# A middle state in place of a block of scores: second prompt block of a RetNet and HGRN2 step on one core

## The chip, the core and the metric

The kernel runs on one core of a Trainium2 chip. The metric is the device time of one launch in microseconds (us). A core has four compute engines that run their own instruction streams and meet at semaphores: TensorE (PE in the profile, its weight loads PEld), VectorE (DVE), ScalarE (ACT) and GpSimd (POOL). SyncE (SP) issues the loads from device memory.

## The reference, cut to what matters

One decoder layer works on 256 prompt tokens and 8 sample tokens. A combined projection `h @ w_in` feeds two recurrences side by side, with 8 heads each; their outputs are normed, gated, projected, merged and followed by a SwiGLU feed-forward part. For the prompt the state starts at zero.

Retention, per head (key width 128, value width 256, decay gamma):

    o_n = sum_{m<=n} gamma^(n-m) (q_n . k_m) v_m
    S_end = sum_m gamma^(255-m) k_m v_m^T

HGRN2, per head (key width 128, value width 128, one forget gate per key channel and token):

    S_t = diag(f_t) S_{t-1} + (1-f_t) i_t^T        o_t = S_t^T q_t

The reference goes through both in chunks, with a state carried from chunk to chunk. Outputs are the tokens and the end states.

## The kernel before, in words

Everything is kept transposed: features on the 128 partitions, the 264 tokens (256 prompt, 8 sample) along the free axis. Weights are fp32 and arrive in chunks of 512 x 256 (512 KB) in a ring of four slots. For each chunk ACT rounds the weights to a high part (`split_hi`, line 466), DVE subtracts to get the low part (`split_lo`, line 776), and PE does 24 matmuls with 264 columns: high x high, high x low, low x high (`use_chunk`, lines 1199 to 1201). The ring keeps ACT and DVE up to four chunks ahead of PE: a new chunk is split once PE has used the one that held its slot.

A head takes 20 chunks, numbered 0 to 19: forget gate and query (0 to 3), rotary query and key (4 to 7), values (8 to 11), HGRN2 values and gate (12 to 15), retention gate (16 to 19). Between them PE runs `attend(i, h)` for the chunks 13 to 16, 18 and 19, which holds the attention of that head:

- 13: transposes of keys and values, and the retention scores. `p4[:, 0:256]` holds the scores of keys of block 1 against all 256 queries, `p4[:, 256:384]` those of block 2 against its own queries (lines 1272 and 1273). DVE multiplies by the decay mask (lines 924 and 925).
- 14: rank-one updates of the 8 sample states (`sample_updates`, line 1238), on a 32-row part of the array each.
- 15: retention output, transposed, for two halves e of the value width: block 1's values with 256 columns of scores, then block 2's with 128 (lines 1292 and 1294). Then the end state from both blocks (line 1299), which ACT copies out (line 596).
- 16: transposes of HGRN2 values and keys (line 1226; the keys are `kbar`, made by POOL), then HGRN2 scores: the two diagonals (line 1312), the block of the second half against the first (line 1314, keys `k_top`), and seven doubling levels inside a block (line 1319).
- 18: the updates of the sample states of HGRN2.
- 19: HGRN2 output (lines 1331 and 1332), its end state from both blocks (line 1334), and the sample queries against their states (line 1344).

These matmuls are in full fp32, which the hardware runs as two passes; the profile counts each pass. The first chunk of the next head is followed by `tail(0)`: three transposes of the sample outputs `o_rows` (line 1250), which ACT has copied to SBUF (line 623).

POOL builds, from the forget gates, the running products `run_f`, `run_g`, the level operands `k_lev`, `q_lev`, and at the end `k_top` and `kbar` (function `levels`, lines 722 to 752). Its instructions run one after the other, with a semaphore `products` that PE waits for at 16.

Head 0 is written apart. Its stages 13 to 16 of `attend` come one chunk later (`stage_of`), and its chunks 16 to 19 write the same two PSUM banks `pA` as before, while its values were collected in another pair. Its POOL work starts later in the head's course, since all norms and constants come first. Heads 1 to 7 are a hardware loop. Then come the merge, the output projection and the feed-forward part, with the same `use_chunk`.

The order of the work is written out by hand per engine; the waits are semaphore counts. An engine executes strictly in its own order.

## Time and profile before

| | before |
|---|---|
| median of 3 runs | 1765.07 us (1764.93 to 1765.18) |
| the profiled execution's own time | 1764.0 us |
| its span from first to last instruction | 1762.2 us |
| mean granted TensorE clock, share of full | 0.997 |
| DVE, ACT, POOL busy | 1078.5, 767.2, 260.4 us |

The page of the profile shows each engine's busy time; the waits view lists what ended each idle stretch of an engine; the timeline gives instructions in order of time, where pieces of equal instructions are merged and the start of the next instruction tells more of PE's pace than a modelled duration.

### The profile page before, as it was taken

What the parts mean: (1) busy time and instruction counts of PE and PEld (TensorE: products, weight loads), DVE (VectorE), ACT (ScalarE), POOL (GpSimd) and SP (SyncE); (2) the same over time, 40 slices, a digit from 0 to 9 for tenths busy, and PEclk for the clock granted to TensorE, in tenths of its full rate; (3) what the DMA queues carried; (4) which work ended last, traced back from release to release, by engine and by line L of the source; (5) the groups of instructions that cost most, each with busy time, mean ns of one, the idle gap of its engine ahead of it and who ended that gap; (6) DMA issues with size and microseconds to landing.
All of it is one profiled execution on the core that took longest, in us unless ns stands there. A gap on an engine that the chain in (4) does not pass through costs nothing.

```text
span 1762.2 us, 37768 instructions
## 1 busy us (share of the span) xinstructions
PE 1744.0 (99%) x14580; PEld 1725.4 (98%) x14580; DVE 1078.5 (61%) x1291; ACT 767.2 (44%) x917; POOL 260.4 (15%) x378
## 2 busy tenths in 40 slices
PE   9999999999999999999999999999999999999997
PEld 9899999999999999999999999999999999999997
DVE  7776776766767755555566655555555555545444
ACT  7354454454554643443443444443444434333332
POOL 0561642733715000000000000000000000000000
PEclk9999999999999999999999999999999999999999
DMA  9666666676666555555566565565555655555553
GB/s 312 182 210 197 195 204 203 182 215 190 206 202 188 181 179 184 185 181 183 183 206 205 173 194 180 179 185 183 180 179 178 190 180 183 183 183 180 188 183 110
DMA packets 390329, 334.11 MB, mean 190 GB/s; under 512 B 12672, under 2 KB 387840, under 8 KB 390272
## 3 DMA queue, kind: packets, MB, share of 16 engines
q1 hardware_dynamic: 370112, 318.58, 58.6%
q10 hardware_dynamic: 20160, 14.72, 2.7%
q8 instruction: 42, 0.69, 0.2%
q14 instruction: 15, 0.12, 0.0%
HBM read 316.93 MB, written 16.32 MB: 189 GB/s over the span
## 4 chain that ended last, share of the span: by engine, by line
PE 97%; POOL 2%; DVE 1%; DMA 0%; SPq 0%; issue 0%; ACT 0%; DVEq 0%
PE pA L1199 15%; PE pA L1201 15%; PE pA L1200 15%; PE pB L1199 13%; PE pB L1201 13%; PE pB L1200 13%; PE p L1199 3%; PE p L1201 3%; PE p L1200 3%; PE p L1319 1%; PE p L1344 1%; PE p L1226 0%; DMA raw<-in_w_in 0%; PE p L1238 0%; PE p L1299 0%; PE p L1292 0%
## 5 line engine op out<-in xcount | busy, mean ns | idle before, releaser
L776 DVE TENSOR_TENSOR lo<-raw,hi 128x1024 fp32r<-128x1024 f32 x567 | 711.5, 1259 | 556.7 <-ACT hi L466 550.5
L466 ACT CAST hi<-raw 128x1024 fp32r<-128x1024 f32 x567 | 593.9, 1048 | 739.5 <-PE pA L1201 358.5
L1199 PE MATMUL pA<-h_hi,hi 128*128 128x264 f32 x1688 | 484.4, 287 | 0.4 <-DVE lo L776 0.4
L1200 PE MATMUL pA<-h_lo,hi 128*128 128x264 f32 x1688 | 478.0, 283 | 0.0
L1201 PE MATMUL pA<-h_hi,lo 128*128 128x264 f32 x1688 | 478.0, 283 | 0.0
L1199 PE MATMUL pB<-h_hi,hi 128*128 128x264 f32 x1472 | 419.2, 285 | 0.5 <-DVE lo L776 0.5
L1201 PE MATMUL pB<-h_hi,lo 128*128 128x264 f32 x1472 | 416.7, 283 | 0.0
L1200 PE MATMUL pB<-h_lo,hi 128*128 128x264 f32 x1472 | 416.7, 283 | 0.0
L1199 PEld LDWEIGHTS pA<-h_hi,hi 128*128 128x128 f32 x1688 | 317.6, 188 | 6.3 <-issue 5.4
L1200 PEld LDWEIGHTS pA<-h_lo,hi 128*128 128x128 f32 x1688 | 317.6, 188 | 0.2
L1201 PEld LDWEIGHTS pA<-h_hi,lo 128*128 128x128 f32 x1688 | 317.5, 188 | 0.0
L1199 PEld LDWEIGHTS pB<-h_hi,hi 128*128 128x128 f32 x1472 | 276.8, 188 | 1.8 <-DVE lo L776 0.7
L1200 PEld LDWEIGHTS pB<-h_lo,hi 128*128 128x128 f32 x1472 | 276.8, 188 | 0.0
L1201 PEld LDWEIGHTS pB<-h_hi,lo 128*128 128x128 f32 x1472 | 276.7, 188 | 0.0
L762 POOL TENSOR_TENSOR x<-x,vec 128x528 f32<-128x528 f32 x8 | 12.2, 1523 | 1186.4 <-DVE sq L1173 1159.0
L1199 PE MATMUL pB<-hid_hi,hi 128*128 128x264 f32 x352 | 99.8, 284 | 0.0
L1199 PE MATMUL pA<-hid_hi,hi 128*128 128x264 f32 x352 | 99.7, 283 | 0.0
L1201 PE MATMUL pB<-hid_hi,lo 128*128 128x264 f32 x352 | 99.6, 283 | 0.0
L1200 PE MATMUL pB<-hid_lo,hi 128*128 128x264 f32 x352 | 99.6, 283 | 0.0
L1200 PE MATMUL pA<-hid_lo,hi 128*128 128x264 f32 x352 | 99.6, 283 | 0.0
L1201 PE MATMUL pA<-hid_hi,lo 128*128 128x264 f32 x352 | 99.5, 283 | 0.0
L1199 PE MATMUL p<-ro_hi,hi 128*128 128x264 f32 x256 | 72.6, 284 | 0.0
(267 smaller groups left out, 2361.7 us busy)
## 6 DMA issues: line engine op xcount, KB each, us to landing
raw<-in_w_fin SPq DMA_DIRECT2D x176, 512.0 KB, 3.5
raw<-in_w_in SPq DMA_DIRECT2D x128, 512.0 KB, 3.7
raw<-in_w_in SPq DMA_DIRECT2D x190, 256.0 KB, 3.4
raw<-in_w_fout SPq DMA_DIRECT2D x88, 512.0 KB, 4.3
raw<-in_w_ret SPq DMA_DIRECT2D x32, 512.0 KB, 4.5
raw<-in_w_out SPq DMA_DIRECT2D x32, 512.0 KB, 4.5
S_ret<-in_s_ret SPq DMA_DIRECT2D x32, 256.0 KB, 3.8
out_ret_s<-S_ret ACTq DMA_DIRECT2D x8, 1024.0 KB, 4.9
```

What stands on the lines that cost most here:

```text
L466: copy(hi[s], raw[s]).then_inc(hi_done, 1)
L762: tt(x2[:, 2 * g:2 * g + 2, :], x2[:, 2 * g:2 * g + 2, :], vec[:, V_FINAL + 2 * g:V_FINAL + 2 * g + 2].rearrange("p (k a) -> p k a", a=1). ...
L776: tt(lo[s], raw[s], hi[s].bitcast(F32), ALU.subtract).then_inc(split_done, 1)
L1199: mm(outs[t][:, ::-1], w_hi, a_hi[:, kt, ::-1], start=(kt == 0), stop=False)
L1200: mm(outs[t][:, ::-1], w_hi, a_lo[:, kt, ::-1], start=False, stop=False)
L1201: last = mm(outs[t][:, ::-1], w_lo, a_hi[:, kt, ::-1], start=False, stop=(kt == CK * n - 1))
L1319: last = mm(p56[:, n // 4, (n % 4) * P:(n % 4) * P + P], k_lev[n][:], q_lev[n][:], start=True, stop=True)
L1344: last = mm(p7[32 * g:32 * g + 32, 0, cols], rows[:, 32 * b:32 * b + 32], state[:, b, :], start=(r == 0), stop=(r == 1), tile_position=(0, ...
```

## The change: what it does

Second-block queries no longer meet first-block keys. In retention, PE makes the state after block 1 (`S_mid`, keys already decayed to the end of block 2) in stage 14, in the idle bank `pA`; ACT copies it to SBUF. DVE makes `q_carry`, the second block's queries times gamma^(n-127) with n counted inside the block, which undoes the decay that is too much. The output of block 2 is its own scores with its own values, plus `S_mid` with `q_carry`. The end state is block 2's part plus `S_mid`, added by DVE instead of copied by ACT. In HGRN2 the operand `k_top` and the block of scores with it go away: PE makes the middle state in stage 18 in `pB`, ACT copies it (`hg_mid`), the query operand `q_lev[7]` meets it in stage 19, and the end state is `hg_mid` times the second block's total forget factor plus block 2's part, on DVE. POOL loses two products. The mask table shrinks to one 128 x 128 block per head and its space takes the `carry` factors. Two buffers of 1024 and 512 bytes per partition are new.

New waits: PE at 15 for `S_mid` and `q_carry`, PE at 19 for `hg_mid`; ACT's two DMAs of end states now wait for DVE; in head 0, PE's chunk 16 waits until `S_mid` is copied out of `pA`; the next head's chunk 4 waits for `hg_end_done`.

```diff
@@ ACT
...
-                        act.wait_ge(p7_full, h * N7 + (SF2 + 1))
-                        act.wait_ge(prompt_out_ret, h * 16 + 16)
-                        copy(ret_stage[:], p7[:, 0, 0:RV]).then_inc(p7_free, 1)
                         act.wait_ge(p7_free, h * N7 + (SF2 + 2))
...
+                    elif step == 14:
+
+                        act.wait_ge(ret_mid_full, h + 1)
+                        copy(S_mid[:], pA[:, 0, 0:RV]).then_inc(ret_mid_done, 1)
+                    elif i == 18:
+
+                        act.wait_ge(hg_mid_full, h + 1)
+                        copy(hg_mid[:], pB[:, 0, 0:HV]).then_inc(hg_mid_done, 1)
...
-                        copy(ohT[:, 0:NP], p4[:, 0, 0:NP])
-                        copy(hg_stage[:], p4[:, 0, 256:384]).then_inc(p4_free, 1)
-                        act.wait_ge(p4_free, h * N4 + (OH5 + 2))
+                        copy(ohT[:, 0:NP], p4[:, 0, 0:NP]).then_inc(p4_free, 1)
+                        act.wait_ge(hg_end_done, h + 1)
...
@@ POOL
-                tt(k_top, hkey[:, 0:P], run_g[:, 0:P], ALU.mult).then_inc(products, 1)
+                tt(kbar[:, 0:P], hkey[:, 0:P], run_g[:, 0:P], ALU.mult).then_inc(products, 1)
                 count[0] += 2
-                step(tt(run_g[:, 0:P], run_g[:, 0:P], run_f[:, NP - 1:NP].broadcast_to([P, P]), ALU.mult))
-                tt(kbar[:, 0:P], hkey[:, 0:P], run_g[:, 0:P], ALU.mult).then_inc(products, 1)
-                count[0] += 1
                 step(tt(kbar[:, P:NP][:, ::-1], hkey[:, P:NP], run_g[:, P:NP], ALU.mult))
...
@@ DVE
-                        tt(ret_scores[:, 0:NP], p4[:, 0, 0:NP], cst[:, bass.ds(h * NP + K_MASK, NP)], ALU.mult)
-                        tt(ret_scores[:, NP:384], p4[:, 0, NP:384], cst[:, bass.ds(h * NP + K_MASK, P)], ALU.mult
-                           ).then_inc(p4_free, 1)
+                        tt(ret_scores[:, 0:NP].rearrange("p (b n) -> p b n", b=2),
...
+                           ALU.mult).then_inc(p4_free, 1)
+                        tt(q_carry, qk[:, 0, P:NP], cst[:, bass.ds(h * P + K_CARRY, P)], ALU.mult).then_inc(carried, 1)
...
+                        dve.wait_ge(p7_full, h * N7 + (SF2 + 1))
+                        dve.wait_ge(ret_mid_done, h + 1)
+                        dve.wait_ge(prompt_out_ret, h * 16 + 16)
+                        tt(ret_stage[:], p7[:, 0, 0:RV], S_mid[:], ALU.add).then_inc(p7_free, 1)
...
-                        nc.vector.tensor_copy(hg_scores[:, 1, :], p4[:, 0, 256:384]).then_inc(p4_free, 1)
+                        dve.sem_inc(p4_free, 1)
...
+                        dve.wait_ge(hg_end_full, h + 1)
+                        dve.wait_ge(prompt_out_hg, h * 16 + 16)
+                        stt(hg_stage[:], hg_mid[:], run_f[:, NP - 1:NP], pB[:, 1, 0:HV], ALU.mult, ALU.add
+                            ).then_inc(hg_end_done, 1)
...
@@ PE, attend
-                    mm(p4[:, 0, 0:NP], qk[:, 1, 0:P], qk[:, 0, 0:NP], start=True, stop=True)
-                    mm(p4[:, 0, NP:384], qk[:, 1, P:NP], qk[:, 0, P:NP], start=True, stop=True).then_inc(p4_full, 1)
+                    for b in range(2):
+                        last = mm(p4[:, 0, b * P:b * P + P], qk[:, 1, b * P:b * P + P], qk[:, 0, b * P:b * P + P],
+                                  start=True, stop=True)
+                    last.then_inc(p4_full, 1)
...
+                    pe.wait_ge(a_free, h * 3 + 3)
+                    mm(pA[:, 0, 0:RV], kd_nat[:, 0, :], v_nat[:, 0, :], start=True, stop=True).then_inc(ret_mid_full, 1)
...
+                    pe.wait_ge(ret_mid_done, h + 1)
+                    pe.wait_ge(carried, h + 1)
...
+                        for b in range(2):
+                            mm(p4[:, 0, e * 256 + b * P:e * 256 + b * P + P], v_nat[:, b, of_e],
+                               ret_scores[:, b * P:b * P + P], start=True, stop=(b == 0))
+                        last = mm(p4[:, 0, e * 256 + P:e * 256 + NP], S_mid[:, of_e], q_carry, start=False, stop=True)
...
-                    mm(p4[:, 0, 256:384], k_top, q_lev[NLEV][:], start=True, stop=True)
...
+                    mm(pB[:, 0, 0:HV], kbar_nat[:, 0, :], hval_nat[:, 0, :], start=True, stop=True).then_inc(hg_mid_full, 1)
...
+                    pe.wait_ge(hg_mid_done, h + 1)
+                    mm(pB[:, 1, 0:HV], kbar_nat[:, 1, :], hval_nat[:, 1, :], start=True, stop=True).then_inc(hg_end_full, 1)
                     for b in range(2):
-                        last = mm(p4[:, 0, 256:384], kbar_nat[:, b, :], hval_nat[:, b, :], start=(b == 0), stop=(b == 1))
-                    last.then_inc(p4_full, 1)
+                        mm(p4[:, 0, b * P:b * P + P], hval_nat[:, b, :], hg_scores[:, 2 * b, :], start=True, stop=(b == 0))
+                    mm(p4[:, 0, P:NP], hg_mid[:], q_lev[NLEV][:], start=False, stop=True).then_inc(p4_full, 1)
...
@@ PE, first_head
+                    if g == 4:
+                        pe.wait_ge(ret_mid_done, 1)
...
```

How the instructions stand. On PE in stage 15 of head 0, before (`p` is a PSUM bank, the names after the arrow are moving and stationary operand):

```order
L1292 MATMUL p<-ret_scores,v_nat 128x256
L1294 MATMUL p<-ret_scores,v_nat 128x128
L1292 MATMUL p<-ret_scores,v_nat 128x256
L1294 MATMUL p<-ret_scores,v_nat 128x128
L1299 MATMUL p<-v_nat,kd_nat 128x256 x2
```

And the same place now, where lines 1216 to 1218 are the chunk's matmuls:

```order
L1317 MATMUL p<-ret_scores,v_nat 128x128 x2
L1319 MATMUL p<-ret_scores,S_mid 128x128
L1317 MATMUL p<-ret_scores,v_nat 128x128 x2
L1319 MATMUL p<-ret_scores,S_mid 128x128
L1322 MATMUL p<-v_nat,kd_nat 128x256
```

Four matmuls of output became six narrower ones, and one of the two for the end state left this stage; it stands in stage 14, ahead of the sample updates:

```order
L1217 MATMUL pB<-h_lo,hi 128x264
L1218 MATMUL pB<-h_hi,lo 128x264
L1304 MATMUL pA<-v_nat,kd_nat 128x256
L1255 MATMUL p<-v_rows,k_only 128x256 x8
L1216 MATMUL pA<-h_hi,hi 128x264
```

On POOL, the end of `levels` in head 0, before (`rg_sig` is the buffer that `k_top` and `kbar` lie in):

```order
L742 TENSOR_TENSOR run_g<-run_g,run_f 128x2x64
L743 TENSOR_TENSOR run_f<-run_f 128x2x64
L746 TENSOR_TENSOR q_lev7<-hquery,run_f 128x128
L747 TENSOR_TENSOR rg_sig<-hkey,run_g 128x128
L749 TENSOR_TENSOR run_g<-run_g,run_f 128x128
L750 TENSOR_TENSOR rg_sig<-hkey,run_g 128x128
L752 TENSOR_TENSOR rg_sig<-hkey,run_g 128x128
```

And now:

```order
L752 TENSOR_TENSOR run_g<-run_g,run_f 128x2x64
L753 TENSOR_TENSOR run_f<-run_f 128x2x64
L756 TENSOR_TENSOR q_lev7<-hquery,run_f 128x128
L757 TENSOR_TENSOR rg_sig<-hkey,run_g 128x128
L759 TENSOR_TENSOR rg_sig<-hkey,run_g 128x128
```

Five products after the last running product are three: the one for `k_top` and the one that carried `run_g` to the end of block 2 are gone, and the two that make `kbar` follow the query operand at once.

## Rows read from the trace of the kernel before

**Rows 1.** The page, engines: busy us, share of the span, instructions.

```profile
PE 1744.0 (99%) x14580; PEld 1725.4 (98%) x14580; DVE 1078.5 (61%) x1291; ACT 767.2 (44%) x917; POOL 260.4 (15%) x378
```

**Rows 2.** Waits, PE: line, waited for, total us, times, longest us.

```profile
PE p L1226 <- POOL rg_sig L752: 3.3, 1, 3.3
```

**Rows 3.** Timeline, PE, head 2: start us, us, what (stages 13, 16, 19, tail).

```profile
196.65 0.60 PE L1272 MATMUL p<-qk 128*128 128x256 f32 x2
197.08 0.38 PE L1273 MATMUL p<-qk 128*128 128x128 f32 x2
...
209.43 0.27 PE L1226 MATMUL p<-cst,hig 128*128 128x128 f32 x1
...
210.32 0.39 PE L1314 MATMUL p<-q_lev,rg_sig 128*128 128x128 f32 x2
210.54 0.27 PE L1230 MATMUL p<-cst,v_parts 128*128 128x128 f32 x1
...
212.58 0.28 PE L1199 MATMUL pA<-h_hi,hi 128*128 128x264 f32 x1
...
222.12 0.61 PE L1334 MATMUL p<-hval_nat,kbar_nat 128*128 128x128 f32 x4
222.66 1.07 PE L1344 MATMUL p<-S_ret,q_only 128*32 128x256 f32 x16
...
227.09 0.49 PE L1250 MATMUL p<-cst,o_rows 128*128 128x128 f32 x3
```

**Rows 4.** Timeline, POOL, end of `levels` in head 0.

```profile
68.38 0.46 POOL L746 TENSOR_TENSOR q_lev<-hquery,run_f 128x128 f32<-128x128 f32 x1
68.79 0.46 POOL L747 TENSOR_TENSOR rg_sig<-hkey,run_g 128x128 f32<-128x128 f32 x1
69.21 0.40 POOL L749 TENSOR_TENSOR run_g<-run_g,run_f 128x128 f32<-128x128 f32 x1
69.68 1.32 POOL L750 TENSOR_TENSOR rg_sig<-hkey,run_g 128x128 f32<-128x128 f32 x1
70.96 0.45 POOL L752 TENSOR_TENSOR rg_sig<-hkey,run_g 128x128 f32<-128x128 f32 x1
```

**Rows 5.** Timeline, DVE, head 0, the split after chunk 17.

```profile
69.38 1.31 DVE L776 TENSOR_TENSOR lo<-raw,hi 128x1024 fp32r<-128x1024 f32 x1 [2.52 <-ACT hi L466]
```

**Rows 6.** Timeline, PE, starts after a wait, and head 0 around stages 14 and 16.

```profile
8.03 0.36 PE L1360 MATMUL pA<-h_hi,hi 128*128 128x264 f32 x1 [1.86 <-DVE h_lo L791]
...
59.68 0.39 PE L1199 MATMUL pA<-h_hi,hi 128*128 128x264 f32 x1
...
71.47 0.33 PE L1226 MATMUL p<-cst,hig 128*128 128x128 f32 x1 [3.28 <-POOL rg_sig L752]
...
76.29 0.28 PE L1199 MATMUL pA<-h_hi,hi 128*128 128x264 f32 x1
```

**Rows 7.** Windows: stretch, its us, busy us by engine, granted clock, DMA.

```profile
6.00:8.00 2.00, 0.17 (x2) 0.01 (x1) 1.08 (x3) 1.63 (x4) 0.00 (x0) 1.00 1.17 325
68.20:71.46 3.26, 0.00 (x0) 0.00 (x0) 1.31 (x1) 1.05 (x1) 3.06 (x6) 1.00 0.38 111
72.90:76.20 3.30, 3.30 (x18) 3.30 (x17) 0.91 (x4) 0.00 (x0) 0.00 (x0) 0.50 1.09 365
```

**Rows 8.** Timeline, ACT, head 0, split after chunk 15 and end-state copy.

```profile
59.30 1.05 ACT L466 CAST hi<-raw 128x1024 fp32r<-128x1024 f32 x1 [1.15 <-PE pB L1201]
...
65.34 0.37 ACT L596 COPY ret_stage<-p 128x256 f32<-128x256 f32 x1 [0.23 <-PE p L1299]
```

**Rows 9.** Timeline, DVE, head 2, stages 15, 18 and 19.

```profile
207.94 0.23 DVE L844 TENSOR_TENSOR v_parts<-hig,v_parts 128x64 fp32r<-128x64 f32 x1
...
220.44 2.15 DVE L1035 SCALAR_TENSOR_TENSOR S_hg<-S_hg,forget,p 128x128 f32<-128x128 f32 x8
...
224.66 0.70 DVE L1046 TENSOR_TENSOR rg_gate<-rg_gate,rg_sig 128x528 f32<-128x528 f32 x1
```

**Rows 10.** Timeline, ACT, head 2, copy of the sample outputs.

```profile
225.39 0.48 ACT L623 COPY o_rows<-p 128x384 f32<-128x384 f32 x1 [0.67 <-ACT hg_stage L618]
```

More of the change, by code:

```diff
@@ L87 @@
 K_MASK = K_ROPE + 4 * T
-K_LEVEL = K_MASK + H * NP
+K_CARRY = K_MASK + H * P
+K_LEVEL = K_CARRY + H * P
 K_IDENT = K_LEVEL + NLEV * P
@@ L187, in build @@
         hg_stage = alloc(heads, "hg_stage", [P, HV])
+        S_mid = alloc(heads, "S_mid", [P, RV])
+        hg_mid = alloc(heads, "hg_mid", [P, HV])
         S_ret = alloc(heads, "S_ret", [P, NS, RV])
@@ L194, in build @@
         q_lev = [alloc(heads, f"q_lev{i}", [P, P]) for i in range(NLEV + 1)]
-        kbar, k_top = rg_sig[:, 0, 0:NP], rg_sig[:, 1, 0:P]
+        kbar, q_carry = rg_sig[:, 0, 0:NP], ret_scores[:, NP:384]
         passing = ExitStack()
@@ L317, in build @@
         first_tile = sem("first_tile")
+        ret_mid_full, ret_mid_done = sem("ret_mid_full"), sem("ret_mid_done")
+        hg_mid_full, hg_mid_done = sem("hg_mid_full"), sem("hg_mid_done")
+        hg_end_full, hg_end_done = sem("hg_end_full"), sem("hg_end_done")
+        carried = sem("carried")
         x_first, first_raw = sem("x_first"), [sem(f"first_raw{i}") for i in range(3)]
@@ L698, in _ @@
             nc.gpsimd.memset(hq_only[:], 0.0).then_inc(query_rows_clear, 1)
-            steps = 2 + 5 * NLEV + 5
+            steps = 2 + 5 * NLEV + 3
             def last_outputs(h):
@@ L923, in head @@
                         dve.wait_ge(p4_full, h * N4 + (SC0 + 1))
[L924 to L926 removed]
+                        tt(ret_scores[:, 0:NP].rearrange("p (b n) -> p b n", b=2),
+                           p4[:, 0, 0:NP].rearrange("p (b n) -> p b n", b=2),
+                           cst[:, bass.ds(h * P + K_MASK, P)].rearrange("p (a n) -> p a n", a=1).broadcast_to([P, 2, P]),
+                           ALU.mult).then_inc(p4_free, 1)
+                        tt(q_carry, qk[:, 0, P:NP], cst[:, bass.ds(h * P + K_CARRY, P)], ALU.mult).then_inc(carried, 1)
                         dve.wait_ge(keys_copied, h + 1)
@@ L1218, in _ @@
                 pe.sem_inc(free, 1)
-            steps = 2 + 5 * NLEV + 5
+            steps = 2 + 5 * NLEV + 3
             def natural(out, src, width, second=None):
@@ L1290, in attend @@
                     pe.wait_ge(p4_free, h * N4 + (OR2 + 1))
+                    pe.wait_ge(ret_mid_done, h + 1)
+                    pe.wait_ge(carried, h + 1)
                     for e in range(2):
-                        mm(p4[:, 0, e * 256:e * 256 + 256], v_nat[:, 0, e * 128:e * 128 + 128],
-                           ret_scores[:, 0:NP], start=True, stop=False)
-                        last = mm(p4[:, 0, e * 256 + P:e * 256 + NP], v_nat[:, 1, e * 128:e * 128 + 128],
-                                  ret_scores[:, NP:384], start=False, stop=True)
+                        of_e = slice(e * 128, e * 128 + 128)
+                        for b in range(2):
+                            mm(p4[:, 0, e * 256 + b * P:e * 256 + b * P + P], v_nat[:, b, of_e],
+                               ret_scores[:, b * P:b * P + P], start=True, stop=(b == 0))
+                        last = mm(p4[:, 0, e * 256 + P:e * 256 + NP], S_mid[:, of_e], q_carry, start=False, stop=True)
                     last.then_inc(p4_full, 1)
                     pe.wait_ge(p7_free, h * N7 + (SF2 + 1))
-                    for b in range(2):
-                        last = mm(p7[:, 0, 0:RV], kd_nat[:, b, :], v_nat[:, b, :], start=(b == 0), stop=(b == 1))
-                    last.then_inc(p7_full, 1)
+                    mm(p7[:, 0, 0:RV], kd_nat[:, 1, :], v_nat[:, 1, :], start=True, stop=True).then_inc(p7_full, 1)
                 elif i == 16:
@@ L1322, in attend @@
                 elif i == 18:
+                    pe.wait_ge(p7_free, h * N7 + (OUTH4 + 1))
+                    pe.wait_ge(b_free, h * 2 + 3)
+                    mm(pB[:, 0, 0:HV], kbar_nat[:, 0, :], hval_nat[:, 0, :], start=True, stop=True).then_inc(hg_mid_full, 1)
                     pe.wait_ge(p4_free, h * N4 + (OUTH4 + 1))
-                    pe.wait_ge(p7_free, h * N7 + (OUTH4 + 1))
                     pe.wait_ge(p56_free, h * N56 + (OUTH3 + 1))
@@ L1398, in head @@
                     pe.wait_ge(free, used)
+                    if g == 1:
+                        pe.wait_ge(hg_end_done, h)
                     for i in range(4):
@@ L1418, in merge_two @@
                     pe.wait_ge(b_free, use + (B_MERGE + 1))
+                    if first and u == 0:
+                        pe.wait_ge(hg_end_done, H)
                     group(k + 4, c + 4, 4, pair_b, h_hi, h_lo)
@@ L1480, in constants @@
     gamma = 1.0 - 2.0 ** (-5.0 - np.arange(H, dtype=np.float64))
-    m, n = np.arange(P)[:, None], np.arange(NP)[None, :]
+    m, n = np.arange(P)[:, None], np.arange(P)[None, :]
     mask = np.where(n >= m, gamma[:, None, None] ** np.maximum(n - m, 0), 0.0)
+    carry = gamma[:, None] ** (np.arange(P)[None, :] - (P - 1.0))
     j = np.arange(64)[None, :]
@@ L1492, in constants @@
     c[:, K_ROPE:K_ROPE + 4 * T] = rope
-    c[:, K_MASK:K_MASK + H * NP] = mask.transpose(1, 0, 2).reshape(P, H * NP)
+    c[:, K_MASK:K_MASK + H * P] = mask.transpose(1, 0, 2).reshape(P, H * P)
+    c[:, K_CARRY:K_CARRY + H * P] = carry.reshape(1, H * P)
     c[:, K_LEVEL:K_LEVEL + NLEV * P] = np.concatenate(level, axis=1)
```

7 lines of the change are left out of this document (2 added, 5 removed).

## The prediction

> **What bounds the kernel now.** I read the page's busy times first, then the waits of PE, then the timeline of PE through one head of the loop and through head 0, and last the granted clock around the one long wait. PE is busy 1744.0 of 1762.2 us, all other engines far less [rows 1]: the kernel ends when PE has gone through its list, so a change is worth the PE time it takes out plus the PE waits it takes out. Of the waits one is large: 3.3 us, once, for POOL [rows 2]. It stands in head 0, where PE wants to transpose `kbar` at stage 16 and POOL has just made it, at 71.47 [rows 6]. The loop heads 1 to 7 show no such wait. So there are two separate questions: what a loop head costs PE, and what becomes of the seam in head 0.
>
> **Prices of PE work.** The pace is read from starts, not from the modelled durations. In head 2 a full fp32 matmul of 256 columns (two passes) takes 197.08 - 196.65 = 0.43 us, one of 128 columns 210.54 - 210.32 = 0.22 us [rows 3]. So a column costs the same in a narrow matmul as in a wide one, within 0.01 us, and weight loads are hidden.
>
> *Scores at 13:* 256 + 128 columns become 128 + 128: 0.43 - 0.22 = 0.21 us less. *Scores at 16:* the block with `k_top` goes: 0.22 less. *Output and state of retention (14, 15):* before 2 x (0.43 + 0.22) + 2 x 0.43 = 2.16; now 6 x 0.22 + 2 x 0.43 = 2.18, of which 0.43 has moved from 15 to 14: 0.02 more. *Output and state of HGRN2 (18, 19):* before 0.43 + 3 x 0.22 = 1.09; now 5 x 0.22 = 1.10, of which 0.22 has moved to 18: 0.01 more. Together 0.21 + 0.22 - 0.03 = 0.40 us less per head. The change thus saves one quarter square of scores in each part, and no more: the columns that the queries spend on the middle state are as many as they spent on the block of scores in the output product.
>
> What the rows don't show is an fp32 matmul between a chunk and the sample updates, which use the array in row parts (stages 14 and 18). The nearest row is the step from fp32 to the column parts at 19: 222.66 - 222.12 = 0.54 us for four passes that should take 0.44 [rows 3], so 0.10 for the change of mode. A chunk pays for that change too before the updates, so I take nothing extra; the upper bound is 0.10 at each of two stages in 8 heads, 1.6 us. Below nothing there is no reason: a mode change is not saved anywhere.
>
> On the narrower matmuls a rule of the Trainium skill speaks against the change: "TensorE: Matmul & The Clock Gate", section "Back-to-back issue gap", says that in a stream of weight-load and matmul pairs both set the spacing, about 81 ns for 128 columns against 131 ns for 512. By that the split matmuls would pay a fixed part each, an estimate of some 64 ns per pass from the page's two figures, and the four passes more per head would cost 8 x 4 x 0.064 = 2.0 us. The 0.43 and 0.22 us above show no such fixed part.
>
> **The loop heads' waits.** The new waits must be met in time. Per place, with head 2:
>
> - `S_mid` at 15: ACT copies it right after its split of the following chunk; that split takes 1.05 us and a copy of this size 0.37 us [rows 8], while PE has the sample updates and a whole chunk of 24 matmuls ahead. Hidden. If that cover went, PE would wait the 0.37 us.
> - The bank of the end state, which stage 16 transposes into: it was freed by ACT, and now by DVE's addition, behind the parts of the values. These end at 207.94 + 0.23 = 208.17 [rows 9]; with an addition no longer than the 0.37 us copy it is free at 208.6, and PE wants it at 209.43 [rows 3]. Hidden, 0.8 us to spare. PE's own time from the end of chunk 14 to this point is unchanged, as 0.43 us only moved. ACT, which now waits for that addition before it issues the DMA, has its next split at the end of chunk 16, at about the same 209.4; even a late split has three chunks of cover.
> - `hg_mid` at 19: ACT copies it behind the split after chunk 18, and PE has chunk 19 in front. Hidden.
> - The copy of `o_rows`, which PE's tail needs after the next head's chunk 0, is the tightest. ACT's queue holds it behind the DMA of the HGRN2 end state, which now waits for DVE. DVE's gate product ends at 224.66 + 0.70 = 225.36, and one product of 128 x 128 out of PSUM takes 2.15 / 8 = 0.27 us [rows 9], so 225.63. ACT had 0.67 us between its last copy and this one, for the DMA's issue, and the copy takes 0.48 [rows 10]: 225.63 + 0.67 + 0.48 = 226.78 against PE's 227.09 [rows 3]. 0.3 us to spare, so nothing in the sum. Behind it in ACT's queue stand one more DMA and the split for the next head, which has its ring of cover.
>
> Seven loop heads: 7 x 0.40 = 2.8 us less.
>
> **Head 0.** Here what PE saves ahead of stage 16 only makes it wait longer for POOL, so the seam is reckoned from POOL. After `q_lev7` at 68.38 POOL ran `k_top` at 68.79, `run_g` at 69.21, the first half of `kbar` at 69.68 and the second at 70.96, and PE started at 71.47 [rows 4, 6]. The first half took 1.32 us where the same form took 0.46 at 68.79. It lies on top of DVE's split at 69.38, which takes 1.31 [rows 5]; POOL finishes 0.3 us after that split does. So POOL seems held by such a product of DVE. Now the first half stands where `k_top` stood, at 68.79, and the second at 69.21, both ahead of the split. It would end at 69.66 and PE start at 69.7.
>
> What may move this is the new wait of chunk 16 for `S_mid`. ACT's split runs from 59.30 to 60.35 and the copy of 0.37 us follows [rows 8], so PE may start chunk 16 at about 60.75, not at 59.68 [rows 6]: 1.1 us later. Stage 15 gives 0.4 us of it back, as 0.43 us moved ahead of the chunk, and there was a little slack before it, so chunk 17 ends some 0.4 us later (between 0 and 1.1) than before. Two things follow, both estimates: the DVE split of 69.38 comes at 69.4 to 70.0, still behind POOL's last start; and the DVE split one chunk earlier comes later too, which pushes POOL by 0.2 us. I take 69.9 for PE's start: 71.47 - 69.9 = 1.6 us less. Of PE's wait of 3.3 us some 1.3 remain, so the delay of chunk 16 is paid out of this wait and costs nothing; without the wait it would cost its 0.7 us.
>
> The wait has a second price. In the stretch of 68.20 to 71.46 PE does nothing, and from 72.90 to 76.20 its granted clock is 0.50, the lower level of 1.2 GHz, and 1.00 around it [rows 7]. From the start of stage 16 to the second step of the next chunk head 0 takes 76.29 - 71.47 = 4.82 us [rows 6], head 2 takes 212.58 - 209.43 = 3.15 [rows 3]: 1.67 us lost. After an idle time of 1.86 us near the start the clock stayed at 1.00 [rows 6, 7]. With some 1.3 us of idle time I expect it to stay, and the 1.7 us come back.
>
> Behind the seam head 0 saves 0.22 at 16, pays 0.22 at 18, and saves 0.21 at 19: 0.2 us.
>
> **Sum.** 2.8 + 1.6 + 1.7 + 0.2 = 6.3 us. The profiled execution took 1764.0 us, so it would take 1757.7. The median of the runs shown, 1765.07, lies 1.07 us above the profiled one; the same saving from it gives 1758.8 us, which is the prediction.
>
> **Rivals.**
>
> *POOL's last product is caught by the split.* If chunk 17 ends as early as before, or POOL is pushed by more, the second half of `kbar` starts after the DVE split has begun and ends 0.3 us behind it: 69.38 + 1.31 + 0.3 = 71.0. The seam then gives 0.5 us, PE is idle for over 2 us, and the clock may fall as before. For it: the margin is a few tenths. Against it: the delay of chunk 16 pushes the split more than it pushes POOL. 2.8 + 0.2 + 0.5 = 3.5 us: 1761.6.
>
> *Narrow matmuls pay.* Each pass more, or each entry into the row parts, costs 0.10 us, the price of the change of mode in [rows 3]: 4 x 8 x 0.10 = 3.2 us for the passes. 1758.8 + 3.2 = 1762.0. Against it stand the equal column prices. The page on the matmul cited above would give its 2.0 us, 1760.8.
>
> *Slower: the seam between heads.* If ACT's copy of `o_rows` comes late behind DVE's end state, PE stops in `tail(0)` of every head. It decides from 0.3 us of delay on, and each 0.1 us beyond costs 8 x 0.1 = 0.8 us; the saving of 6.3 us is gone at 0.3 + 0.8 = 1.1 us of delay, and with 1.5 us the time is 1758.8 + 8 x 1.2 = 1768.4. For it: ACT, DVE and PE are now chained in strict order there. Against it: every link has a duration in the rows, and they don't add up to 1.1 us more.
>
> *It doesn't do what it says.* If PE didn't set the end in the loop, the 0.40 us per head would go into waits; then only the seam counts: 1765.07 - 3.3 = 1761.8. Against it: the loop heads show no PE wait.
>
> **Chances and range.** Forecast 0.64 (own range 1757.6 to 1760.0), split catches POOL 0.17, narrow matmuls pay 0.09, no gain in the loop 0.05, slower 0.05. The range of eight in ten is 1757.5 to 1762.2: below, the seam at its best (69.4 without the push) and some tenths; above, the first two rivals with half of the mode changes' bound. What can be told from no change here is 0.2%, 3.5 us, so below 1761.5 counts as faster. The forecast, half of the first rival, half of the second and a part of the fourth lie there: faster 0.80, same 0.16, slower 0.04 (the slower rival less the part that stays within 0.2%).
>
> **What would show it.** Right: PE's loop period is 0.40 us shorter in heads 1 to 7; stage 16 of head 0 starts at 69.4 to 70.0; the clock stays at 1.00 behind it; chunk 16 of head 0 starts about 1 us later, with `S_mid` as the releaser. Wrong: PE waits for ACT at `tail(0)`; a gap ahead of the sample updates larger than before; the first or second half of `kbar` at 1.3 us in POOL; a stretch at clock 0.50 between 70 and 76 us. The prediction falls if the period shrinks by less than 0.3 us, or the clock falls again.

## The result, and the profile after

| | before, run beside it | after |
|---|---|---|
| median | 1764.47 us (1763.69 to 1765.18, 6 runs) | 1758.01 us (1757.69 to 1758.19, 6 runs) |
| the profiled execution | 1764.0 us, span 1762.2 | 1757.99 us, span 1756.2 |
| mean granted TensorE clock | 0.997 | 0.998 |

The ratio is 0.9964, with a 95% interval of 0.9954 to 0.9974: 6.5 us faster. The forecast was 1758.8. The total came out nearly as foreseen, but of its four terms one was too large and one had the wrong sign. That is what the rest is about.

The engines' line of the page of after, to be set beside [rows 1]:

```profile
PE 1739.1 (99%) x14612; PEld 1721.3 (98%) x14612; DVE 1081.6 (62%) x1299; ACT 767.0 (44%) x917; POOL 254.6 (14%) x362
```

PE is still the bound at 99%. It has 32 recorded passes more (four per head) and 4.9 us less busy time. POOL has lost 16 instructions, two per head.

PE's waits of after, which answer to [rows 2] (line, waited for, total us, times, longest us):

```profile
PE p L1243 <- POOL rg_sig L759: 1.3, 1, 1.3
...
PE pA L1216 <- issue: 0.6, 1, 0.6
...
PE p L1255 <- DVE hg_scores L1037: 0.4, 1, 0.4
```

The wait for POOL went from 3.3 to 1.3 us. New ones stand beside it, each once and in head 0: 0.6 us at chunk 16 (the wait for `S_mid`, which the trace puts down to issue), and 0.4 us ahead of the sample updates of stage 18, for DVE's copies of the level scores. The second was not in the prediction. A third, of 0.2 us in stage 13 at 55.22, for DVE's `v_parts`, wasn't either; it lies ahead of the wait for POOL, which still sets the start of stage 16.

**The seam of head 0.** POOL, the split of DVE, PE's start of stage 16 and of the chunk behind it, in after (start us, us, what); they answer to [rows 4 to 6]:

```profile
68.19 0.46 POOL L756 TENSOR_TENSOR q_lev<-hquery,run_f 128x128 f32<-128x128 f32 x1
68.60 0.46 POOL L757 TENSOR_TENSOR rg_sig<-hkey,run_g 128x128 f32<-128x128 f32 x1
69.01 0.46 POOL L759 TENSOR_TENSOR rg_sig<-hkey,run_g 128x128 f32<-128x128 f32 x1
```
```profile
69.45 1.23 DVE L783 TENSOR_TENSOR lo<-raw,hi 128x1024 fp32r<-128x1024 f32 x1 [2.17 <-ACT hi L473]
```
```profile
60.00 0.36 ACT L612 COPY S_mid<-pA 128x256 f32<-128x256 f32 x1
```
```profile
60.47 0.36 PE L1216 MATMUL pA<-h_hi,hi 128*128 128x264 f32 x1 [0.64 <-issue]
...
69.52 0.33 PE L1243 MATMUL p<-cst,hig 128*128 128x128 f32 x1 [1.26 <-POOL rg_sig L759]
...
72.05 0.37 PE L1216 MATMUL pA<-h_hi,hi 128*128 128x264 f32 x1
72.50 0.28 PE L1216 MATMUL pA<-h_hi,hi 128*128 128x264 f32 x1
...
75.78 0.44 PE L1255 MATMUL p<-hv_rows,k_only 32*128 32x128 f32 x8 [0.37 <-DVE hg_scores L1037]
```

Both halves of `kbar` take 0.46 us now, since the last one starts 0.44 us ahead of DVE's split at 69.45, where before one of them ran for 1.32 us under it. The granted clock over the same two stretches as in [rows 7] and over the whole seam (stretch, its us, busy us by engine, granted clock, DMA):

```profile
68.20:71.46 3.26, 2.00 (x18) 1.94 (x18) 1.65 (x2) 1.69 (x3) 1.27 (x3) 1.00 0.68 204
72.90:76.20 3.30, 2.93 (x30) 2.69 (x29) 2.28 (x7) 0.90 (x1) 0.00 (x0) 1.00 1.01 258
64.00:80.00 16.00, 14.36 (x124) 13.87 (x122) 11.00 (x26) 5.23 (x10) 5.00 (x11) 1.00 0.68 193
```

The stretch that ran at 0.50 before, the level of 1.2 GHz, runs at 1.00 now, 2.4 GHz.

**Where the 6.0 us of the two spans went.** From the start of stage 13 in head 0 to that in head 1: 72.50 us before (54.20 to 126.70), 69.21 after (53.95 to 123.16), 3.29 less. One head of the loop, from the first transpose of stage 13 in head 2 to that in head 3, before and after:

```profile
196.21 0.38 PE L1226 MATMUL p<-cst,qk 128*128 128x128 f32 x2
...
265.70 0.38 PE L1226 MATMUL p<-cst,qk 128*128 128x128 f32 x2
```
```profile
192.34 0.38 PE L1243 MATMUL p<-cst,qk 128*128 128x128 f32 x2
...
261.48 0.38 PE L1243 MATMUL p<-cst,qk 128*128 128x128 f32 x2
```

69.49 us against 69.14: 0.35 less, times 7 heads 2.45. The remaining 0.25 is the start: stage 13 of head 0 begins 0.25 us earlier. That varies from execution to execution, with the waits for loads and norms and the clock at the beginning (before, before_filler and before_kbar_last, which are alike up to there, have 54.20, 53.94 and 54.62), and is no part of the change.

### The profile page after: what moved, and what is told of

Read it like the earlier page. It is cut to its first block, busy times and chain, and to the rows that moved or that the text cites. A ratio compares the mean times of both kernels' runs of the same rounds, so it can differ in the third digit from the quotient of the medians.

```text
span 1756.2 us, 37862 instructions
## 1 busy us (share of the span) xinstructions
PE 1739.1 (99%) x14612; PEld 1721.3 (98%) x14612; DVE 1081.6 (62%) x1299; ACT 767.0 (44%) x917; POOL 254.6 (14%) x362
## 4 chain that ended last, share of the span: by engine, by line
PE 96%; POOL 2%; DVE 1%; DMA 0%; issue 0%; SPq 0%; ACT 0%; DVEq 0%
PE pA L1216 15%; PE pA L1218 15%; PE pA L1217 15%; PE pB L1216 13%; PE pB L1218 13%; PE pB L1217 13%; PE p L1216 3%; PE p L1218 3%; PE p L1217 3%; PE p L1340 1%; PE p L1367 1%; PE p L1243 0%; DMA raw<-in_w_in 0%; PE p L1317 0%; PE p L1255 0%; POOL q_lev L747 0%
```

## The experiments

The theory: the gain is three separate things, 0.35 us in each loop head, a seam that ends 1.7 us earlier because POOL's last product starts ahead of DVE's split, and a clock that stays up because PE idles for less. The rivals: the gain at the seam comes from the delay of chunk 16, which moves the split (the delay, not POOL's two products); or the clock has to do with the work done, not with the idle time; or narrower matmuls cost something that is hidden in the sums.

### hgrn2_only and retention_only: one part of the change at a time

hgrn2_only has the retention part as before, so no `S_mid` and no delay of chunk 16 (in extract, against after):

```diff
-                    mm(pA[:, 0, 0:RV], kd_nat[:, 0, :], v_nat[:, 0, :], start=True, stop=True).then_inc(ret_mid_full, 1)
...
+                    for b in range(2):
+                        last = mm(p7[:, 0, 0:RV], kd_nat[:, b, :], v_nat[:, b, :], start=(b == 0), stop=(b == 1))
...
```

> Only the HGRN2 part changed, retention as before. Theory (columns plus the seam in head 0): stages 16, 18, 19 give 0.21 us per loop head, 7 x 0.21 = 1.5 us; POOL ends as early as in the changed kernel, so PE starts stage 16 of head 0 some 1.6 us earlier, the clock stays at 1.00 (1.6 us more), less a new wait of about 0.4 us at stage 18. Together 4.3 us: about 1760.2 us against 1764.5. Rival (the delay of chunk 16 by S_mid is what keeps DVE's split off POOL's last product): without that delay the split catches it, POOL's last product takes 1.3 us, PE starts at about 71.0, the gain is 1.5 + 0.5 = 2 us and the clock may fall: about 1762.5 us.

retention_only has the HGRN2 part as before, with `k_top` and the product behind it on POOL (in extract, against after):

```diff
...
+                tt(k_top, hkey[:, 0:P], run_g[:, 0:P], ALU.mult).then_inc(products, 1)
+                count[0] += 2
+                step(tt(run_g[:, 0:P], run_g[:, 0:P], run_f[:, NP - 1:NP].broadcast_to([P, P]), ALU.mult))
                 tt(kbar[:, 0:P], hkey[:, 0:P], run_g[:, 0:P], ALU.mult).then_inc(products, 1)
...
```

> Only the retention part changed, HGRN2 as before. Theory: stages 13 to 15 give about 0.15 to 0.18 us per loop head, 1.1 us in 7 heads; in head 0 PE waits for POOL as before, until about 71.4 us, so nothing is won there, but chunk 16 starts later, so the idle time is 2.8 instead of 3.3 us. If the clock falls as before: about 1763.4 us. If the shorter idle time is enough for the clock to stay: 1.6 us less, about 1761.8 us. Rival (the whole gain is that of matmul columns, equal in both parts): 1761.3 us here, half of 6.5.

Measured: hgrn2_only 1759.11 us (1758.92 to 1759.39), ratio 0.9970 [0.9959, 0.9981]; retention_only 1763.16 us (1761.64 to 1766.96), ratio 0.9997 [0.9988, 1.0006]. The kernel before, beside both, had 1764.06. So some 5 of the 6.5 us are the HGRN2 part (4.3 were expected), and the retention part by itself can't be told from no change.

In hgrn2_only the two last rows of POOL, and the split on DVE's side was at 69.39:

```profile
68.76 0.46 POOL L755 TENSOR_TENSOR rg_sig<-hkey,run_g 128x128 f32<-128x128 f32 x1
69.17 0.46 POOL L757 TENSOR_TENSOR rg_sig<-hkey,run_g 128x128 f32<-128x128 f32 x1
```

There is no delay of chunk 16 here, and yet POOL's last product slips through ahead of the split, with 0.2 us to spare; PE waits 1.5 us and the clock is 1.00. That takes down the rival of the prediction by which the split catches POOL unless chunk 16 is late, and the rival named above that the delay makes the gain. In retention_only the delay is there and POOL's two products too:

```profile
69.12 0.40 POOL L758 TENSOR_TENSOR run_g<-run_g,run_f 128x128 f32<-128x128 f32 x1
69.60 1.53 POOL L759 TENSOR_TENSOR rg_sig<-hkey,run_g 128x128 f32<-128x128 f32 x1
```
```profile
PE p L1241 <- POOL rg_sig L761: 3.2, 1, 3.2
```
```profile
72.90:76.20 3.30, 3.30 (x23) 3.30 (x22) 0.62 (x2) 0.50 (x2) 0.00 (x0) 0.68 1.07 347
```

POOL is caught, the wait is 3.2 us and the clock falls. Its loop heads take 69.34 us (196.36 to 265.70) and those of hgrn2_only 69.28 (192.61 to 261.89), so of the 0.35 us the retention part gives 0.15 and the HGRN2 part 0.21.

### pool_back: POOL's two products put back, all else as after

```diff
+                if first:
+                    tt(rg_sig[:, 1, 0:P], hkey[:, 0:P], run_g[:, 0:P], ALU.mult).then_inc(extra, 1)
+                    tt(rg_sig[:, 1, P:NP], run_g[:, 0:P], run_f[:, NP - 1:NP].broadcast_to([P, P]), ALU.mult
+                       ).then_inc(extra, 1)
+                    pool.wait_ge(extra, 2)
```

> The changed kernel with two products of 128 x 128 put back on POOL in head 0 alone, ahead of kbar, where k_top and run_g stood; their results are not used. Theory (the two products and the split they pushed kbar into were worth the seam): kbar's first half starts behind DVE's split at 69.45 and takes 1.3 us again, PE starts stage 16 at about 71.3, the idle time is about 3 us; 1.8 us lost and, if the clock falls again, 1.6 more: 1759.5 to 1761.3 us against 1758.0. Rival (the delay of chunk 16 is what moved the seam): 1758.0 us, no change.

Measured: 1761.75 us (1760.1 to 1763.09), ratio 0.9985 [0.9976, 0.9994]; 3.7 us slower than after, a little more than the 1.5 to 3.3 expected, for 0.9 us of work on an engine that is busy for 14% of the span. POOL and DVE at the seam, PE's wait and the clock:

```profile
69.16 0.40 POOL L760 TENSOR_TENSOR rg_sig<-run_g,run_f 128x128 f32<-128x128 f32 x1
69.64 1.54 POOL L763 TENSOR_TENSOR rg_sig<-hkey,run_g 128x128 f32<-128x128 f32 x1
71.14 0.45 POOL L765 TENSOR_TENSOR rg_sig<-hkey,run_g 128x128 f32<-128x128 f32 x1
```
```profile
69.64 1.23 DVE L789 TENSOR_TENSOR lo<-raw,hi 128x1024 fp32r<-128x1024 f32 x1 [2.21 <-ACT hi L474]
```
```profile
PE p L1249 <- POOL rg_sig L765: 3.2, 1, 3.2
```
```profile
68.20:71.46 3.26, 0.25 (x3) 0.04 (x1) 1.23 (x1) 1.04 (x1) 3.10 (x6) 1.00 0.60 180
72.90:76.20 3.30, 3.30 (x18) 3.30 (x18) 0.54 (x2) 0.08 (x1) 0.00 (x0) 0.55 1.08 358
```

The product that starts with the split at 69.64 ends 0.3 us after it, at 71.18. Head 0 takes 72.71 us where after takes 69.21: 3.5 us. Counted from stage 13, stage 16 starts 1.87 us later than in after, 0.9 for the two products and 1.1 because one behind them takes 1.54 us in place of 0.46 (POOL starts them 0.1 earlier); the clock costs 1.63 more. So with all else of the change in place the gain at the seam is gone; the two products make it, by their own time and by where they leave the last ones against the split.

The Trainium skill has a rule for such a meeting, on the page "SBUF — State Buffer", section "Who interferes with whom": DVE and GpSimd share a pair of ports to SBUF, locked for a whole instruction, and a DVE operation with two SBUF inputs takes it against a GpSimd operation that reads SBUF; whichever comes second stands still until the first is done. The rows agree where POOL comes second: 1.54 us beside a split of 1.23, and 0.46 where it came first, as in after at 69.01. The other side shows too, but weaker: a split that begins beside no product takes 1.21 to 1.23 us. In hgrn2_only it begins 0.24 us before POOL is done and takes 1.32, and one in after begins 0.40 us before POOL's product of 64.77 is done and takes 1.48:

```profile
64.78 1.48 DVE L783 TENSOR_TENSOR lo<-raw,hi 128x1024 fp32r<-128x1024 f32 x1 [0.22 <-ACT hi L473]
```

So it is longer by 0.1 and 0.25 us, less than the overlap in both.

### before_filler: the kernel before, with PE kept busy through the wait

Twelve small matmuls in head 0 alone, into a bank that is overwritten right after, behind the wait for that bank and ahead of the one for POOL:

```diff
+                    pe.wait_ge(p7_free, h * N7 + (TI3 + 1))
+                    if isinstance(h, int):
+                        for _ in range(FILL):
+                            mm(p7[:, 0, 0:P], ones[:], ones[:], start=True, stop=True)
                     pe.wait_ge(products, h * steps + steps)
-                    pe.wait_ge(p7_free, h * N7 + (TI3 + 1))
```

> The kernel before with 12 idle matmuls of 128 columns in head 0, in the stretch in which PE waits for POOL (12 x 0.22 = 2.6 of 3.3 us); their results are overwritten. Theory (the clock fell because PE idled): the granted clock stays at 1.00 through 72 to 77 us, POOL and the start of stage 16 stay at 71.5 us, and 1.6 us are won, less up to 0.4 us at stage 18: 1762.9 to 1763.3 us against 1764.5. Rival (the clock fell for another reason, or costs nothing since another engine is late): 1764.5 us, no change.

Measured: 1762.48 us (1762.13 to 1763.03), ratio 0.9990 [0.9980, 0.9999]. The last product of POOL is late as in the kernel before, but the clock is up:

```profile
69.44 1.31 POOL L751 TENSOR_TENSOR rg_sig<-hkey,run_g 128x128 f32<-128x128 f32 x1
```
```profile
PE p L1227 <- POOL rg_sig L753: 0.7, 1, 0.7
```
```profile
68.20:71.46 3.26, 2.56 (x23) 2.37 (x23) 1.41 (x1) 0.80 (x1) 2.89 (x5) 1.00 0.29 84
72.90:76.20 3.30, 3.30 (x30) 3.30 (x30) 2.12 (x7) 0.00 (x0) 0.00 (x0) 1.00 1.07 360
```

So the clock is a price of its own, 1.6 us by medians (1764.06 to 1762.48), apart from the wait itself, and what brings it on here is that PE does nothing through the wait. In the two traces the way from the start of stage 16 to the second step of the next chunk is 1.62 us shorter (4.82 to 3.20), and 0.2 of that is lost again at stage 18.

### kbar_last and before_kbar_last: the transposes of `kbar` moved to the end of stage 16

```diff
-                    pe.wait_ge(products, h * steps + steps)
+                    pe.wait_ge(products, h * steps + (5 * NLEV))
...
-                    natural(p7[:, 0, 256:512], kbar, 128).then_inc(p7_full, 1)
...
                     last.then_inc(p56_full, 1)
+                    pe.wait_ge(products, h * steps + steps)
+                    natural(p7[:, 0, 256:512], kbar, 128).then_inc(p7_full, 1)
```

The order is turned in all heads. In before_kbar_last the matmul with `k_top` goes to the end as well.

> The changed kernel with stage 16 in another order: PE waits first for POOL's level operands alone, does the value transposes, the diagonals and the seven levels (about 2 us), and only then waits for kbar and transposes it. Theory (what is left of the seam is PE's wait of 1.3 us, and behind it DVE's level copies, for which stage 18 waits 0.4 us): the 1.3 us go, the wait at stage 18 grows to 0.6 to 0.8 us, since DVE still has its split of 69.45 first: about 1757.1 us against 1758.0. Rival (PE's lead is taken back in full by DVE at stage 18): 1758.0 us.

> The kernel before with stage 16 in that other order (kbar's transposes and the block with k_top at the end). Theory (the seam, not the quarter squares, carries over half of the gain): PE has 2 us of work to do in the wait, the rest of the wait is about 1 us, the clock stays at 1.00; 2.0 + 1.6 us won, less about 1 us at stage 18, where the level copies come late: about 1761.5 us against 1764.1. Rival (the columns carry the gain): 1764 us, no change clear of noise.

Measured: kbar_last 1756.51 us (1756.22 to 1757.3), ratio 0.9959 [0.9945, 0.9972]; before_kbar_last 1760.94 (1760.61 to 1761.45), ratio 0.9982 [0.9973, 0.9991]. PE in kbar_last, head 0:

```profile
68.02 0.27 PE L1243 MATMUL p<-cst,hig 128*128 128x128 f32 x1
...
70.35 0.38 PE L1243 MATMUL p<-cst,rg_sig 128*128 128x128 f32 x2
70.49 0.37 PE L1216 MATMUL pA<-h_hi,hi 128*128 128x264 f32 x1
...
74.27 0.44 PE L1255 MATMUL p<-hv_rows,k_only 32*128 32x128 f32 x8 [0.43 <-DVE hg_scores L1037]
```

Stage 16 starts without a wait, and by the time PE comes to `kbar` at 70.35 POOL is done. The wait at stage 18 was expected to grow to 0.6 to 0.8 us; it stayed at 0.43: DVE's copies of the levels begin at 71.28, 1.5 us earlier than in after, as do the matmuls behind stage 16. In before_kbar_last the wait for POOL is still 1.0 us, the clock is 1.00 behind it, and the wait at stage 18 is the 1.0 us that was expected: about half of the change's gain can be had without the change, by an order that lets POOL be late.

### scores_first and mid_first: the two new waits

scores_first is kbar_last with DVE's work on the scores of stage 16 (`level_scores`, the same lines as a function) set ahead of its split in head 0; mid_first is after with ACT's copy of `S_mid` set ahead of its split in head 0. In extract, one below the other:

```diff
+                    if first and step == 16:
+                        level_scores(h)
...
+                    elif step == 16 and not first:
+                        level_scores(h)
```
```diff
+                    if first and step == 14:
+                        act.wait_ge(ret_mid_full, h + 1)
+                        copy(S_mid[:], pA[:, 0, 0:RV]).then_inc(ret_mid_done, 1)
...
-                    elif step == 14:
+                    elif step == 14 and not first:
```

> As kbar_last, and in head 0 DVE does the scores and level copies of stage 16 ahead of its split of the chunk four ahead. Theory (DVE's order is what stage 18 waits for): the wait at stage 18 goes, 0.6 to 0.8 us less than kbar_last: about 1756.5 us. Rival (the late split stops PE later): a wait of PE for the split in the next head, 1757.1 us or more.

> The changed kernel with one order turned in head 0: ACT copies S_mid ahead of its split after chunk 15 instead of behind it. Theory (PE's wait for S_mid at chunk 16, 0.6 us, is paid out of the wait for POOL): chunk 16 starts about 0.5 us earlier, PE then waits 0.5 us longer for POOL, and the time is unchanged, 1758.0 us. Rival (the wait at chunk 16 costs): 0.5 us less, 1757.5 us. If DVE's split now comes early enough to catch POOL's last product: 1 us more, 1759 us.

Measured: scores_first 1756.77 us (1756.36 to 1757.08), ratio 0.9959 [0.9945, 0.9973], against kbar_last on the same chip 1756.51: no difference that can be told. In its trace the wait of 0.4 us is gone and head 0 takes 67.45 us where kbar_last takes 67.89, but stage 13 of head 0 begins 0.33 us later in it and all behind head 0 takes 0.31 us longer (121.55 to 1754.6 against 121.66 to 1754.4); that the order costs the 0.31 is not shown. mid_first 1757.84 (1757.55 to 1758.46), ratio 0.9965 [0.9951, 0.9978]; after had 1758.01. The wait at chunk 16 is gone, and the one for POOL has grown:

```profile
PE p L1246 <- POOL rg_sig L762: 1.5, 1, 1.5
```

1.5 us instead of 1.3, where the theory had 0.5 more. In both traces PE starts stage 16 0.51 us after POOL starts its last product (69.40 and 69.91 here, 69.01 and 69.52 in after): POOL sets the time, and the 0.6 us at chunk 16 cost nothing to speak of as long as that wait stands behind, as the prediction had it.

### narrower: more passes for the same columns

The two state matmuls of retention, 256 columns each, are split in halves:

```diff
-                    mm(pA[:, 0, 0:RV], kd_nat[:, 0, :], v_nat[:, 0, :], start=True, stop=True).then_inc(ret_mid_full, 1)
+                    for e in range(2):
+                        last = mm(pA[:, 0, e * P:e * P + P], kd_nat[:, 0, :], v_nat[:, 0, e * P:e * P + P],
+                                  start=True, stop=True)
+                    last.then_inc(ret_mid_full, 1)
...
```

> The changed kernel with its two state matmuls of retention (256 columns each) cut into halves of 128, in all heads: four more passes per head, as many as the change itself added, for the same columns. Theory (cost goes by column): 0.01 us per split, 16 splits, 0.2 us: 1758.2 us. Rival (a narrow pass pays a fixed part): 0.06 to 0.10 us per pass, 32 passes, 2.0 to 3.2 us more: 1760.0 to 1761.2 us.

Measured: 1758.04 us (1757.72 to 1758.25), ratio 0.9966 [0.9954, 0.9978], against 1758.01 of after. 32 passes more, and 0.03 us. No fixed part per pass shows here. The Trainium skill's "TensorE: Matmul & The Clock Gate", section "Back-to-back issue gap", gives the spacings from which the prediction estimated 64 ns for a pass; by that these 32 passes would have cost 2.0 us. For full fp32 matmuls of 128 and 256 columns, which run as pairs of passes, the measurement decides against it.

### all_three: the three edits together

The edits of kbar_last, scores_first and mid_first in one kernel.

> scores_first with the same turn of order on ACT in head 0. Theory (there PE no longer waits for POOL at stage 16, so the wait at chunk 16 is not covered by anything): 0.4 to 0.5 us less than scores_first, about 1756.3 us. Rival (DVE's later split, or POOL's level operands, take it back): 1756.8 us.

Measured: 1755.93 us (1755.47 to 1756.52), ratio 0.9954 [0.9940, 0.9967]; 2.1 us under after and 8.2 under the kernel before run beside it (1764.12), the fastest of all. Its PE waits, all that come to 0.2 us or more:

```profile
PE p L1241 <- DVE ones L790: 1.2, 1, 1.2
PE pA L1392 <- DVE h_lo L801: 1.0, 1, 1.0
PE pB L1224 <- DVE lo L786: 0.7, 2, 0.5
PE pA L1224 <- DVE lo L786: 0.5, 1, 0.5
PE pA L1392 <- DVE lo L822: 0.2, 1, 0.2
```

What is left are waits of the start, for the first loads and norms. Head 0 takes 66.96 us here, against 69.21 in after, 67.89 in kbar_last and 67.45 in scores_first. So of the 2.1 us of this kernel's lead over after 1.5 are kbar_last's, by medians, and the turn on ACT, which gave nothing to speak of in mid_first, is worth 0.49 us of head 0 where PE no longer waits for POOL behind it; 0.4 to 0.5 was expected.

## Why the prediction was right and where it was wrong

**The loop heads: the term was too large.** It said 0.40 us less per head; the runs show 0.35, so 2.45 us in place of 2.8. Stage by stage, as the time from the last matmul of the chunk ahead to the second of the chunk behind, less two steps of 0.12 (so for stage 13 after: 194.00 - 192.22 - 0.24 = 1.54):

| | predicted | before | after | difference |
|---|---|---|---|---|
| 13, scores | -0.21 | 1.75 | 1.54 | -0.21 |
| 14, sample updates, now with `S_mid` | +0.43 | 0.63 | 1.07 | +0.44 |
| 15, output and state | -0.41 | 2.18 | 1.78 | -0.40 |
| the chunk behind 15 | 0 | 2.76 | 2.79 | +0.03 |
| 16 | -0.22 | 2.79 | 2.56 | -0.23 |
| 18 | +0.22 | 0.58 | 0.80 | +0.22 |
| the chunk behind 18 | 0 | 2.76 | 2.79 | +0.03 |
| 19 | -0.21 | 2.74 | 2.53 | -0.21 |

Each stage came out within 0.01 us of its price. The step that failed is that the chunks cost what they did: behind stages 15 and 18, where the change doesn't touch the work, they take 0.03 us more each. (The rows add up to 0.33 less; the last 0.02 lie in hundredths at the other chunks.) The one behind 15 in after:

```profile
202.61 0.28 PE L1217 MATMUL pA<-h_lo,hi 128*128 128x264 f32 x1
202.73 0.29 PE L1218 MATMUL pA<-h_hi,lo 128*128 128x264 f32 x1
...
205.40 0.27 PE L1243 MATMUL p<-cst,hig 128*128 128x128 f32 x1
```

From 202.61 to 205.40 are 2.79 us, where before the same stretch takes 2.76 (206.67 to 209.43). retention_only has the slower pitch too, 0.122 us per matmul at the start of that chunk, and hgrn2_only has 0.120; so it comes with the retention part. But narrower, which has the retention part with the matmul ahead of that chunk in halves, takes 2.76 there again, and 0.02 more in stage 15. What makes a chunk slower stays open. The mode changes at stages 14 and 18, for which the prediction kept an upper bound of 0.10 us each, cost nothing extra.

**The seam: right in its mechanism, slightly better in size.** Counted from the start of stage 13, stage 16 of head 0 starts 15.57 us later, where before it was 17.27: 1.70 us against the 1.6 of the sum. The step in it that failed is the push: POOL was to be delayed by 0.2 us by an earlier split, and it is by 0.06 (its `q_lev7` starts 14.24 us after stage 13, before 14.18). pool_back, hgrn2_only and retention_only together show that the place of POOL's last product against DVE's split is the cause. The rival by which the split catches it, which had 0.17, was nearer than its chance suggests: the margin is 0.44 us in after and 0.2 in hgrn2_only and mid_first.

**The clock: right in size, on thinner ground than it looked.** From the start of stage 16 to the second step of the next chunk head 0 takes 72.50 - 69.52 = 2.98 us, before 4.82 [rows 6]; of the 1.84, 0.22 is the block with `k_top`, and 1.62 the clock, against 1.7. before_filler gives it alone as 1.6 by medians. The weak place is a row that it leaned on: the idle time of 1.86 us near the start, after which the clock stayed at 1.00 in before, comes back in mid_first as 1.95 us and in before_kbar_last as 1.87, and there the clock falls behind it. Behind the 1.2 to 1.5 us that are left at this seam with the change's POOL work (after, hgrn2_only, narrower, mid_first) it stayed.

**Behind the seam: wrong.** 0.2 us less was predicted; it is 0.04 more. 0.22 and 0.21 are saved at 16 and 19, but stage 18 takes 0.47 more, where 0.22 was counted: the wait of 0.37 at 75.78 above, for DVE's seven copies of the level scores. These are in after

```profile
72.78 2.85 DVE L1037 COPY_PREDICATED hg_scores<-cst,p 128x128 f32<-128x128 int32 x7 [0.15 <-DVE hv_rows L1026]
```

and so end at 75.63, 3.58 us after PE began the chunk between 16 and 18 (72.05). Of such chunks there is only one in head 0, as its stages 13 to 16 come one chunk later; with the matmul of the middle state it lasts 3.4 us. The loop heads have two chunks there, and no wait. It isn't the change's instructions that bring it about. before_filler, which has none of them but the full clock, waits as long at the same place:

```profile
77.46 0.44 PE L1239 MATMUL p<-hv_rows,k_only 32*128 32x128 f32 x8 [0.36 <-DVE hg_scores L1025]
```

In the profiled execution of before the slow clock covered more than half of it. It still held PE at the start of that chunk,

```profile
75.53 0.57 PE L1199 MATMUL pA<-h_hi,hi 128*128 128x264 f32 x1
```

where the second step begins 0.76 us later (76.29, [rows 6]) against 0.45 in after (72.05 to 72.50). Stage 18 of head 0 takes 0.76 us there and 0.58 in head 2, so 0.2 of a wait was left. And the slow clock covers only what of that chunk it reaches: 0.50 lasts to 76.2 us in before, where the chunk starts at 75.53, but to 75.85 in pool_back and 74.95 in retention_only, where it starts at 75.73 and 75.96, and these two wait 0.37 and 0.34 us like after. The prediction took the clock back as pure gain, and did not ask what the slow clock had been hiding.

**The covers.** Chunk 16 of head 0 waits as foreseen and it is paid out of POOL's wait (mid_first). The copy of `o_rows` is released by DVE's `hg_stage`, as foreseen, and ends 0.42 us ahead of PE, where 0.3 was the estimate; ACT's copy and PE's tail in head 2:

```profile
221.97 0.48 ACT L633 COPY o_rows<-p 128x384 f32<-128x384 f32 x1 [1.70 <-DVE hg_stage L1062]
```
```profile
222.87 0.49 PE L1267 MATMUL p<-cst,o_rows 128*128 128x128 f32 x3
```

So the slower rival, a seam between heads, did not come about. DVE's addition for retention's end state ends at 204.48 and PE wants the bank at 205.40: 0.9 us to spare, 0.8 estimated.

**The total.** Against the sum of 6.3 the loop gave 0.35 us less, stage 18 0.25 less, the clock 0.05 less and the seam 0.13 more, which makes 5.8; the profiled execution then happened to start 0.25 earlier, which makes the 6.0 by which the profiled times differ. The medians differ by 6.5, since the profiled execution of before lies 0.5 below its median. That 1758.8 came as near as 0.8 us is in part luck: the median of three that it was taken from, 1765.07, lay 1.1 above the profiled execution, while after's median lies on its own, and the sum that was 0.5 too large made up for half of that.

## What to carry to other kernels

A product on an idle engine can be dear: 0.9 us on POOL cost 3.7 us here, because it pushed the next one under a long operation of DVE and PE idled long enough to lose its clock. So where PE waits once for a long time, price the wait and the clock behind it apart, and first look whether PE's own order lets the late operand come last, which gave 3.1 us on the kernel before with no change in the work. And when a seam closes, look at the next handover behind it: as far as the slow clock reached into the next chunk, it gave the other engines time.

## What the hardware showed beyond what was expected

A POOL product of 0.46 us takes 1.31 to 1.54 us when it starts with or during DVE's split of 128x1024, and is done some 0.3 us after it; started 0.2 us ahead of the split it isn't stretched at all.

The clock fell in five of the twelve traces while PE had work, and each time 0.50 lasted 3.4 us, read in steps of 0.1 us: 72.8 to 76.2 in before, 71.55 to 74.95 in retention_only, 72.45 to 75.85 in pool_back, 8.15 to 11.55 in mid_first and 8.35 to 11.75 in before_kbar_last. It began up to 1.3 us after PE had taken up its work again (before: 71.47 and 72.8). Idle stretches of PE of 3.2 to 3.3 us were followed by it in all three traces that have one, those of 0.6 to 1.5 us in none. Those of 1.9 us, at the start, went either way: 1.86 and 1.87 us left the clock at 1.00 in before and pool_back, 1.87 and 1.95 us in before_kbar_last and mid_first did not. The last one, and the granted clock behind it, in the columns of [rows 7]:

```profile
8.13 0.56 PE L1386 MATMUL pA<-h_hi,hi 128*128 128x264 f32 x1 [1.95 <-DVE h_lo L801]
```
```profile
8.30:11.50 3.20, 3.20 (x15) 3.20 (x16) 2.37 (x4) 2.95 (x6) 0.00 (x0) 0.50 1.15 326
```

So the same idle time can cost the clock in one execution and not in the next; what decides is not shown.

The executions of the kernel before may differ for that reason: they took 1762.2 to 1762.8 us at a mean granted clock of 0.998, 1763.7 to 1764.8 at 0.997, 1764.7 to 1765.4 at 0.996, and pool_back (1760.1 to 1763.1) and retention_only (1761.6 to 1767.0) spread in the same way. An estimate from the traces fits: 3.4 us at half the clock take 1.7 of 1762 us, 0.001, off the mean, so 0.998 would be no such stretch, 0.997 one and 0.996 two. That is argued, as only one of these executions has a trace. The kernels without the long idle stretch stay within 0.5 us (after, narrower, hgrn2_only) to 1.1 us (kbar_last). So the fastest runs of before, at 1762.2, are about where before_filler is with its 1762.48, and a part of what the change gains, by medians, is gained against the clock and not against the work.
